# Scaling the rows of every second chunk of the other half on GpSimd instead of ScalarE

### What is the reference?

```python
def rmsnorm(x, w):
    y = x32 * lax.rsqrt(jnp.mean(x32 * x32, axis=-1, keepdims=True) + EPS)
    return (y * w.astype(jnp.float32)).astype(x.dtype)
...
xm = rmsnorm(x, norm_w[l]) * (1.0 + sc_x) + sh_x
cm = rmsnorm(ctx, norm_w[l]) * (1.0 + sc_c) + sh_c
parts_x, (qx, kx, vx) = split_heads(xm @ w_in[l], rotary=True)
...
ret_x = bidir_retention(qx, kx, vx, lg[0], lg[1], s_f, s_b)
y_x = merge_branches(parts_x, ret_x, conv_w[l], conv_b[l], gn_w[l], w_a[l], w_b[l], w_out[l])
x = x + g_x * y_x
return rmsnorm(x, final_norm_w)
```

### What was edited?

For the odd chunks s = 3, 5, ... 15 of the other half, the multiplication by 1/rms leaves ScalarE's `scaled` and is done by GpSimd, right after GpSimd has made the factors of the same pair. These seven chunks count in a semaphore of their own, `xs_p`; the transposes on TensorE and the next load into the slot wait for whichever semaphore belongs to the chunk.

```diff
+def scaled_by(s):
+
+    on_pool = [t for t in range(2, 16) if t % 2]
+    if s in on_pool:
+        return "xs_p", on_pool.index(s) + 1
+    return "xs", s + 1 - sum(t < s for t in on_pool)
...
                     if not half:
-                        e.wait_ge(S["xs"], 2 * idx + 2)
+                        for s in (2 * idx, 2 * idx + 1):
+                            e.wait_ge(S[scaled_by(s)[0]], scaled_by(s)[1])
...
             def scaled(idx):
                 for s in (2 * idx, 2 * idx + 1):
                     i = XC_SLOT[s]
+                    if scaled_by(s)[0] == "xs_p":
+                        continue
                     e.wait_ge(S["rs"], s + 1)
                     e.activation(out=xs(s), in_=xc[i], func=AF.Copy, scale=rsb[i]).then_inc(S["xs"], 1)
...
+            def scaled(idx):
+                s = 2 * idx + 1
+                if scaled_by(s)[0] == "xs_p":
+                    i = XC_SLOT[s]
+                    e.wait_ge(S["rs"], s + 1)
+                    e.tensor_scalar(out=xs(s), in0=xc[i], scalar1=rsb[i], scalar2=None, op0=ALU.mult).then_inc(S["xs_p"], 1)
+
             rms(0)
             rms(1)
+            scaled(1)
             for p in range(8):
                 rms(p + 2)
+                scaled(p + 2)
...
                     if XC_PREV[s] is not None:
-                        e.wait_ge(S["xs"], XC_PREV[s] + 1)
+                        e.wait_ge(S[scaled_by(XC_PREV[s])[0]], scaled_by(XC_PREV[s])[1])
```

More of the change, by code:

```diff
@@ L134 @@
     "cgh_z cgh cgh_h c1 conv t1 scR gate wo_s td res y "
-    "ms rs kfo gT0 kfc stb kfb qfb Fmul rstd nmr A mix e_part e_ms e_rs"
+    "ms rs xs_p kfo gT0 kfc stb kfb qfb Fmul rstd nmr A mix e_part e_ms e_rs"
 ).split()
```

### Where does the old version spend its time?

The page is one execution under the profiler, slowest core; times in us unless marked ns, Lnnn a source line. Parts: engine busy times, 40 slices in busy tenths (PEclk is TensorE's granted clock), DMA queues, the critical chain, the costliest instruction groups (busy, mean ns, idle before and its releaser), DMA issues.

```text
span 892.0 us, 15005 instructions; the slowest of 8 cores (889.3 to 892.0 us)
## 1 busy us (share of the span) xinstructions
PE 813.2 (91%) x4785; PEld 405.2 (45%) x4872; DVE 456.6 (51%) x1090; ACT 390.1 (44%) x682; POOL 336.0 (38%) x372
## 2 busy tenths in 40 slices
PE   0079999999987999999999999999999999999996
PEld 0045445555544454545444444444444444444443
DVE  2458525787677867658524423443265511343336
ACT  3589646888567555546442221222122211122122
POOL 0136423655567754545410213212242233232333
PEclk9999999999999999999999999999999999999998
DMA  7988942230191000001210573345007070035143
GB/s 245 286 271 196 212 96 84 78 107 11 22 160 35 4 7 5 7 4 25 46 26 1 104 133 48 58 84 96 1 1 142 13 178 0 9 110 166 36 154 141
DMA packets 23426, 75.81 MB, mean 85 GB/s; under 512 B 2859, under 2 KB 9131, under 8 KB 21686
## 3 DMA queue, kind: packets, MB, share of 16 engines
q0 software_dynamic: 5328, 27.27, 18.6%
q1 hardware_dynamic: 18022, 47.59, 16.4%
HBM read 93.72 MB, written 8.39 MB: 114 GB/s over the span
## 4 chain that ended last, share of the span: by engine, by line
PE 81%; ACT 6%; DVE 4%; DMA 4%; issue 3%; SPq 1%; POOL 1%; DVEq 0%; ACTq 0%; POOLq 0%
PE P L350 66%; PE P L727 6%; DMA wt<-ada_w 4%; ACT tm L928 3%; PE P L383 2%; PE P L432 2%; PE P L405 1%; DVE vb L1241 1%; ACT st L920 1%; PE P L493 1%; PE P L595 1%; PE P L604 1%; DVE cm L1249 1%; PE P L517 1%; PE P L596 0%
## 5 line engine op out<-in xcount | busy, mean ns | idle before, releaser
L350 PE MATMUL P<-xmt,vb 128*128 128x512 bf16 x1251 | 281.1, 379 | 4.7 <-DVE wt L1327 2.0
L350 PEld LDWEIGHTS P<-xmt,vb 128*128 128x128 bf16 x1280 | 124.5, 98 | 152.6 <-issue 3.9
L350 PE MATMUL P<-wt,xmt 128*128 128x512 bf16 x667 | 156.0, 382 | 5.4 <-ACT xmt L784 3.8
L350 PE MATMUL P<-xmt,wt 128*128 128x512 bf16 x488 | 115.9, 379 | 2.4 <-ACT tm L928 0.9
L1513 POOL TENSOR_TENSOR kz<-tm,wt 128x1024 bf16<-128x1024 f32 x16 | 45.7, 2857 | 161.6 <-DVE wt L1327 161.6
L350 PEld LDWEIGHTS P<-wt,xmt 128*128 128x128 bf16 x688 | 65.3, 98 | 78.7 <-issue 6.8
L350 PEld LDWEIGHTS P<-xmt,wt 128*128 128x128 bf16 x512 | 48.8, 98 | 55.1 <-issue 1.8
L1346 DVE SCALAR_TENSOR_TENSOR tm<-tm,P 128x512 f32<-128x512 f32 x32 | 22.0, 688 | 88.1 <-PE P L350 88.1
L1529 POOL TENSOR_TENSOR st<-st,tm 128x512 bf16<-128x512 bf16 x32 | 39.8, 1244 | 66.3 <-DVE tm L1346 66.3
L1290 DVE TENSOR_TENSOR wt<-P,wt 128x512 f32<-128x512 f32 x32 | 22.2, 693 | 81.3 <-ACT wt L956 81.3
L350 PE MATMUL P<-vb,wt 128*128 128x512 bf16 x256 | 61.7, 387 | 1.3 <-DVE wt L1290 1.3
(11 more groups left out here) (178 smaller groups left out, 1168.6 us busy)
## 6 DMA issues: line engine op xcount, KB each, us to landing
kz<-x SPq DMA_DIRECT2D x24, 512.0 KB, 7.6
wt<-x SPq DMA_DIRECT2D x24, 512.0 KB, 4.7
vb<-w_conv POOLq DMA_DIRECT2D x16, 512.0 KB, 10.2
out<-wt SPq DMA_DIRECT2D x15, 512.0 KB, 3.6
st<-ada_w SPq DMA_DIRECT2D x2, 2048.0 KB, 14.3
wt<-ada_w SPq DMA_DIRECT2D x2, 2048.0 KB, 29.2
vb<-w_mix POOLq DMA_DIRECT2D x8, 512.0 KB, 11.4
cm<-rope SPq DMA_DIRECT2D x33, 64.0 KB, 3.7
```

The source lines that it names most:

```text
L350: ins = e.matmul(pf(b)[:, 0:wid], lhsT=lhs_(k), rhs=rhs_(k), start=(k == 0), stop=(k == 7))
```

### How long did it take before?

| what | value |
|---|---|
| median of three runs | 893.96 us (893.22 to 899.49) |
| the profiled execution, its own time | 893.61 us |
| span of its slowest core (all cores: 889.3 to 892.0) | 892.0 us |
| TensorE matmul busy | 813.2 us, 91% |
| VectorE busy | 456.6 us, 51% |
| ScalarE busy | 390.1 us, 44% |
| GpSimd busy | 336.0 us, 38% |
| chain that ended last, TensorE's share | 81% |
| the same, ScalarE / VectorE / DMA / GpSimd | 6% / 4% / 4% / 1% |

### What happened to the run time?

The kernel now needs 0.94% more time.

The changed kernel takes 902.7 us (median of ten runs) against 893.75 us for the kernel before (median of ten). The ratio is 1.0094, 95% interval 1.0079 to 1.0109: slower by about 0.9%. The profiled execution took 902.15 us, with a span of 900.5 us on its slowest core.

A forecast was written before the change was run, and what follows sets the result against it. The prediction took TensorE's nearly gapless chain to bound the loop, with ScalarE setting the time only where TensorE waits for it. Only the start's 0.8 us counted: 893.96 - 0.8 = 893.2 us, range 891.4 to 895.4.

The forecast's parts named there:

- TensorE and ScalarE are both full in the loop: Loop over the other half, 75 to 100 us: TensorE busy 24.84 of 25.00 us, ScalarE all 25.00.
- ScalarE's freed time buys nothing there: Later in the loop: seven scalings of about 1.1 us leave ScalarE, without gain.
- the scaling takes 1.1 us on GpSimd: Each moved scaling: estimated 1.1 us on GpSimd, from a one-input cast of 1024 elements at 1.04 us.
- GpSimd keeps up (22.8 of 25 us): In the loop: about four turns per 25 us raise GpSimd from 18.4 to some 22.8 us, still keeping up.
- TensorE's wait of 1.21 us for the modulation at the loop's start would shrink by 0.8 us: Loop's start: modulation begins near 55.1 instead of 55.90, so the wait falls to about 0.4 us.
- the stages behind pass a gain on: Behind the loop's start: stages where TensorE is the limit pass on the 0.8 us.
- The other side: Loop: scaling costs 2.86 us, GpSimd wants 29.8 us per 25, about 901 us; slower by over 1% had chance 0.04.

The follow-up runs named there:

- the short operation: The changed kernel with GpSimd scaling only columns 0 to 383 of each of the seven chunks, the other 640 left unscaled; 897.9 us, ratio 1.0022 to the kernel before.

### Why was the prediction wrong?

The forecast was 893.2 us, 0.8 us less than before; measured were 902.7 us, 8.9 us more. The main cause: scaling one chunk (128x1024) takes GpSimd 2.85 us, and with it a turn of the loop over the other half (one pair of chunks) needs 7.06 us of GpSimd, 7.72 where it also issues a transfer, while TensorE needs 6.07. Seven turns took 50.0 us instead of 42.4. With only 384 columns scaled (1.25 us) or with a cast in its place (1.04 us), and all else as changed, the turns were 6.07 us again, and the loss fell from 0.9% to 0.2%.

- **That TensorE and ScalarE are both full in the loop, and that ScalarE's freed time buys nothing there: right.** ScalarE fell from 25.00 to 16.21 us between 75 and 100 us; with the short operation TensorE's turn stayed at 6.07 us.
- **That the scaling takes 1.1 us on GpSimd: wrong; this is the step that failed.** The prediction took it from a cast of 1024 elements (1.04 us), as if every operation with one input stream went at that pace. It measured 2.85 us. The cast on these very rows takes 1.04 us, and a multiplication by a constant 2.78 us: it is the kind of operation, not the shape, the number of partitions or the column of factors. All seven took 2.852 to 2.858 us, so VectorE's work beside them is not the reason either.
- **That GpSimd keeps up (22.8 of 25 us): wrong by the same term.** The sum should have had four scalings of 3.02 us with their gap: 18.4 + 12.1 = 30.5 us wanted in 25. Also, a busy share is a poor measure of room here: in the changed kernel GpSimd waited for no other engine from one scaling to the next, yet its records sum to 7.10 us of 7.72, the rest being gaps between its own dependent steps.
- **That TensorE's wait of 1.21 us for the modulation at the loop's start would shrink by 0.8 us: right for a short operation, and not in every execution.** With 1.25 us for each scaling, that wait fell to 0.55 us and the loop from first to last transposes took 50.1 instead of 50.9 us. But in a second profiled execution of the kernel before, the wait was not there to be saved: TensorE's matmuls in that turn took longer (1.86 instead of 1.05 us for the transposes), and the loop took 51.4 us. In the run with the cast they did as well, and the loop took 51.8 us. The whole forecast gain was read from one execution. With 2.85 us TensorE waited 2.58 us for the first chunk that GpSimd scaled, and the gap between the first two transposes grew by 1.8 us.
- **That the stages behind pass a gain on: wrong, as the run with only 384 columns scaled shows.** There a rotation table, for the chunk before the last of the loop, landed 18.3 us after its issue, VectorE stood for 2.56 us, and the kernel was 0.22% slower (0.07 to 0.37%) instead of 0.8 us faster. In the kernel before, that table landed 16.2 us after its issue at 80.1 us, that is at 96.3, and VectorE wanted it at 96.88: only 0.6 us of room. What made it later was not tried by itself. The 1 MB of weights that GpSimd issues behind its scaling came 0.9 us ahead of the rows that share the DMA engines, instead of 2.3 us, which would fit. But with every second scaling on GpSimd they came 0.1 us ahead and VectorE waited only 1.2 us, so the cause stays open.
- **The other side, as it was named (the scaling as dear as a two-input form, 2.86 us, and about 901 us): this is what happened.** Its own figures, 4.8 us too many in every four turns, make 8.4 us over seven turns and not the 7 that it put down, so some 902.4 us; 902.7 were measured. Slower by over 1% was given a chance of 4 in 100; the loss is 0.9%, at the edge of that. That "within 1%", with 95 in 100, came true is luck: a gain was forecast. The row of 2.86 us was of the same shape and type, and the row trusted in its place was of another operation; with two rows so far apart, and neither of them the operation in question, the range, which ended at 895.4 us, was much too narrow.

The Trainium skill, in "GPSIMD Engine Reference", section 4.1 Engine selection, says of GpSimd that 1-input elementwise work is roughly line-rate. This case agrees for the cast (1.04 us for 1024 columns) and disagrees for the multiplication by one scalar (2.85 us, 2.5 ns per column); the measurement decides.

### What carries over to other kernels?

The price of an operation on GpSimd is read from a row of the same operation, not from another with the same shape: a cast and a multiplication by one scalar differ by 2.7 times. Before work is moved to an engine with a low busy share, sum what that engine does in one turn of the loop, its gaps between dependent steps included, and hold it against the turn of the engine that is full. And before a gain at a loop's start is counted, look whether the transfers that are needed at its end have room: here it was 0.6 us. Whether a small wait is there at all should be read from more than one execution.

### What did the runs show of the hardware?

VectorE's additions of two bf16 operands in SBUF (512 columns) took 0.43 us each throughout the loop before. They are longer where they overlap GpSimd's decays; groups of VectorE between 45 and 112 us, before and (second fence) after:
```profile
L1117 DVE TENSOR_TENSOR tm<-tm 128x512 bf16<-128x512 bf16 x16 | 6.8, 426 | 1.7
```
```profile
L1128 DVE TENSOR_TENSOR tm<-tm 128x512 bf16<-128x512 bf16 x16 | 12.4, 775 | 5.8 <-POOL kz L1411 4.5
```
They average 0.78 us after the change. The seven that overlap a decay took 0.71 to 1.11 us: the one that starts at 91.97 us ends at 93.08, while GpSimd's decays run from 90.74 to 92.79. Of the six that lie within a scaling, four took 0.60 to 1.01 us and two 0.42 and 0.43; those beside the tiny operations on the factors alone stayed at 0.42 to 0.43. The Trainium skill, in "SBUF — State Buffer", section Who interferes with whom, says that a VectorE instruction with two SBUF inputs contends with a GpSimd instruction that reads SBUF; the rows beside the decays agree, the two additions within a scaling that kept 0.42 and 0.43 us do not. The effect did not set the time of the changed kernel, since GpSimd itself did not wait in the steady turn; with the cast these additions averaged as much, 0.79 us, and the turns were 6.07 us.

A wait of some us at the end of the loop can cost more than itself. With the short operation, TensorE's granted clock averaged 0.86 between 100 and 112 us, so it ran at the lower of its two levels (1.2 GHz) for a part of it. Four matmuls that followed the wait took 1.87 us (0.47 us each), where 0.81 us was enough for three (0.27 us each) in the kernel before.
